# Routing stage of an encoder layer: every query projection one tile later among the expert tiles

**Profiler page.** One profiled execution on the slowest core, in us unless ns is written; L12 is line 12 of the kernel. 1 busy time (PEld: TensorE's weight loads), 2 busy tenths in 40 slices (PEclk: granted clock), 3 DMA queues, 4 the chain that ended last, 5 costly groups with the idle time before them and its releaser, 6 DMA issues.

```text
span 1659.6 us, 26501 instructions
## 1 busy us (share of the span) xinstructions
PE 1602.0 (97%) x8400; PEld 1264.0 (76%) x8400; DVE 1275.8 (77%) x2706; ACT 763.1 (46%) x1199; POOL 915.6 (55%) x709
## 2 busy tenths in 40 slices
PE   7999999989999999999979999999999999999995
PEld 6877745568888878888868777877877787787773
DVE  3886765528888888888638888888888888888887
ACT  5454446543344354555444444444444444444443
POOL 3375140046887890000036677777777777777773
PEclk9999999999999999999999999999999999999998
DMA  5321260075454466777896999999999999999996
GB/s 194 120 71 63 52 203 1 1 242 178 140 184 147 152 197 216 263 245 253 278 378 209 384 366 362 377 372 363 362 387 363 363 371 377 363 362 386 365 356 219
DMA packets 194343, 426.69 MB, mean 257 GB/s; under 512 B 22752, under 2 KB 107488, under 8 KB 194144
## 3 DMA queue, kind: packets, MB, share of 16 engines
q1 hardware_dynamic: 143312, 272.87, 46.2%
q0 software_dynamic: 45056, 134.38, 20.9%
q10 hardware_dynamic: 5904, 18.56, 3.0%
HBM read 389.69 MB, written 36.04 MB: 257 GB/s over the span
## 4 chain that ended last, share of the span: by engine, by line
PE 68%; POOL 3%; DMA 3%; issue 2%; ACT 2%; DVE 1%; SPq 0%; DVEq 0%; ACTq 0%; POOLq 0%
PE psum L2281 21%; PE psum L2268 14%; PE psum L199 13%; PE psum L2270 7%; PE psum L1571 5%; PE psum L2297 3%; PE psum L1782 3%; POOL u_lo_early L1449 1%; DMA u_raw<-in_peer_u 1%; POOL u_lo L1449 1%; ACT wq_hi L1386 1%; DMA acts_first<-gel 1%; POOL wq_lo L1458 0%; DMA wq_raw<-in_w_query 0%; DVE x_sb L2224 0%
## 5 line engine op out<-in xcount | busy, mean ns | idle before, releaser
L2014 POOL DMA_INDIRECT rows<-in_peer_v,row_i x248 | 293.8, 1185 | 106.8 <-issue 62.3
L2014 POOL DMA_INDIRECT spot<-acts_first,spot_i x256 | 281.1, 1098 | 100.2 <-issue 94.0
L2268 PE MATMUL psum<-h2hi,u_hi 128*128 128x512 f32 x1016 | 257.5, 396 | 6.4 <-ACT h2hi L2105 6.4
L2268 PEld LDWEIGHTS psum<-h2hi,u_hi 128*128 128x128 f32 x1016 | 189.7, 189 | 70.7 <-DVE u_lo L2135 13.4
L2083 ACT ACTIVATE gel<-pre 128x256 f32<-128x256 f32 x128 | 53.6, 418 | 344.2 <-DVE pre L2145 338.7
L2281 PE MATMUL psum<-v_hi,w_hi 128*128 128x512 f32 x512 | 202.2, 395 | 2.9 <-DVE w_lo L2158 2.8
L2135 DVE TENSOR_TENSOR u_lo<-u_raw,u_hi 128x1024 fp32r<-128x1024 f32 x126 | 154.4, 1225 | 65.3 <-ACT u_hi L2073 52.8
L2281 PE MATMUL psum<-v_lo,w_hi 128*128 128x512 f32 x512 | 201.9, 394 | 0.0
L2281 PE MATMUL psum<-v_hi,w_lo 128*128 128x512 f32 x512 | 200.3, 391 | 0.0
L2187 DVE SCALAR_TENSOR_TENSOR x_sb<-rows,factor,x_sb 128x512 f32<-128x512 f32 x248 | 184.2, 743 | 0.0
L2140 DVE TENSOR_TENSOR v_lo<-v_raw,v_hi 128x1024 fp32r<-128x1024 f32 x128 | 156.0, 1219 | 7.6 <-ACT v_hi L2078 7.6
(11 more groups left out here) (275 smaller groups left out, 3465.8 us busy)
## 6 DMA issues: line engine op xcount, KB each, us to landing
u_raw<-in_peer_u SPq DMA_DIRECT2D x256, 512.0 KB, 6.1
v_raw<-in_peer_v SPq DMA_DIRECT2D x128, 512.0 KB, 8.5
acts_first<-gel SPq DMA_DIRECT2D x64, 256.0 KB, 3.1
gates<-chunk ACTq DMA_DIRECT2D x32, 512.0 KB, 5.7
g_in<-gates SPq DMA_DIRECT2D x32, 512.0 KB, 4.4
wring<-in_w_in SPq DMA_DIRECT2D x24, 512.0 KB, 3.4
wq_raw<-in_w_query SPq DMA_DIRECT2D x16, 512.0 KB, 4.9
w_out<-in_w_out SPq DMA_DIRECT2D x1, 4096.0 KB, 13.9
```

The lines of the kernel that those rows point to most:

```text
L2014: return pool.indirect_dma_start(dst, None, src, bass.IndirectOffsetOnAxis(ap=index[:, which, column:column + 1], axis=0))
L2268: pe.matmul(bank, u_hi[:, s % 2, k, :], h2hi[:, k, :], start=(k == 0), stop=False)
```

**Old kernel.**

- time, median of 3 runs: 1660.52 us (1658.61 to 1661.81)
- the profiled execution: time, span: 1661.64 us, 1659.6 us
- TensorE busy over the span: 1602.0 us (97%)
- routing stage, TensorE's first tile to the gates' first one-hot: 333.7 to 622.7 us
- one query, 24 matmuls (L1571), on the chain: 5.45 us
- scores of one query, 8 instructions (L1581), on the chain: 0.89 us
- 376 to 481 us: TensorE, VectorE, GpSimd busy: 103.77, 88.20, 75.83 us
- 580 to 623 us: TensorE, VectorE, GpSimd busy: 42.01, 35.75, 41.77 us

**Computes.**

```python
def peer_ffn(h, w_query, sub_keys, u, v):          # h: 512 tokens x 1024
    qp = (h @ w_query).reshape(B, T, PEER_HEADS, 2, PEER_QDIM // 2)      # 8 heads, 2 halves
    s = jnp.einsum('bthcd,hcnd->bthcn', qp, sub_keys).astype(jnp.float32)
    top_s, top_i = lax.top_k(s, PEER_TOPK)         # 16 of 128, per head and half
    cand_s = top_s[..., 0, :, None] + top_s[..., 1, None, :]
    ...
    best_s, pos = lax.top_k(cand_s, PEER_TOPK)     # 16 of 256
    eidx = jnp.take_along_axis(cand_i, pos, axis=-1)
    gate = jax.nn.softmax(best_s, axis=-1)
    ...
        a = jax.nn.gelu(jnp.einsum('nd,ned->ne', xt, ue), approximate=False)
        return jnp.einsum('ne,ned->nd', a * gt, ve)
```

**Modification.** The constant that places the queries goes from 1 to 2. Every query, its scores, the load and the split of the weights two queries ahead, and the products that pick the key numbers on GpSimd move by one tile number. Query 0 stood behind tile 3 and stands behind tile 4; query 15 stood behind tile 48 and stands behind tile 49. The order of the tiles and all the work are the same. Until then the stage's first tiles on TensorE were 2 and 3, query 0, 4; they are now 2, 3, 4, query 0.

```diff
     HC = 2 * PH
     WSLOTS, SSLOTS = 3, 4
-    FIRST_QUERY = 1
+    FIRST_QUERY = 2
```

**Effect.** Run time stayed within half a per cent, up by 0.28%.

The changed kernel takes 1665.82 us as the median of 18 runs (1661.18 to 1670.61); the kernel before, timed again with it, takes 1661.37 us (1657.48 to 1666.79). The ratio is 1.0028, with a 95% interval of 1.0018 to 1.0038: slower by about 4.5 us.

What follows compares the result with a forecast made beforehand. TensorE was taken to bound the kernel, its steady period unchanged. Idle time at the start rising from 6.2 to about 9.4 us loses about 2.5 us, with the end just covered: 1663.0 us, range 1659.5 to 1666.5.

Steps and rivals of the forecast that it cites:

- The main cause: Start of the stage: TensorE idles from 339.43 to 347.88 us, 8.45 us, because tile 4 now stands before query 0.
- Tile 4 cannot come sooner by itself: Start: the first three weight loads and the loads of tiles 4 and 5 keep their order; tile 4 ready at 347.88 us.
- What TensorE gets back: Tiles 4 to 6: Gelu that stopped tile 4 for 2.00 us comes about 1 us earlier; 1.50 us before tile 6 goes.
- The size of the start: TensorE's listed idle time at the start goes from 6.2 to about 9.4 us; about 2.5 us lost, delaying everything behind.
- an allowance for restarts: Start, TensorE: a few tenths of uncertainty at the restarts, stated with the idle sum that gives about 2.5 us lost.
- The end was said to be just covered: End: last scores 2.72 us later in order, VectorE's routing about 5 us later, just covered by its 6.6 us wait.
- The way to slower that the prediction named: Earlier tile 6 load only slows tiles 4 and 5, Gelu still ends at 351.5, VectorE's slack runs out: 4 to 5 us, 1665.

**Why the prediction was right in its direction and short in its size.**

**The main cause was foreseen, and shown.** The change is slower because TensorE stands empty for 8.37 us in front of tile 4, a time that query 0 filled before. The prediction said that with query 0, the first of the 16 query projections, behind tile 4 TensorE would stand empty until that tile, the first to be loaded within the stage, is there, for 8.45 us. Moving query 0 alone made the kernel 1666.05 us, beside 1662.0 before (ratio 1.0023); leaving it in place and moving the other 15 queries made it 1661.37 us (0.9989). One query's place makes nearly the whole slowdown: it was the only work placed there that could run while tile 4 was loaded, cast and its rest taken.

**Tile 4 cannot come sooner by itself: right.** Its load and cast kept their place behind the query weights: the cast began 10.48 us behind the start of tile 2, the stage's first on TensorE, and 10.50 us behind it before the change. With its load and cast put in front of those weights and the first Gelus behind its cast, the same order of queries took 1662.12 us (0.9999).

**What TensorE gets back: too little was expected.** Before, TensorE waited 2.00 us for a Gelu in the middle of tile 4 and 1.50 us in front of tile 6. The prediction expected about 1 us of the first to remain and the second to go. Both went: TensorE's listed idle time from tile 2 to query 1 is 8.37 + 0.18 = 8.55 us instead of 2.53 + 0.18 + 2.00 + 1.50 = 6.21. The Gelu came 1 us earlier, as forecast; the rest of its wait went because tile 4 ran slowly. With the empty time filled by extra matmuls tile 4 ran at its usual pace, and 0.72 us of that wait were left.

**The size of the start fell short by a term that the sum did not have.** The prediction put the loss at 2.5 us, from 3.2 us more idle time and an allowance for restarts; at query 1 it is 3.24 us. The idle time grew by 2.34 us, and tile 4 took 4.38 us instead of 2.72 (1.66 us more, at a granted clock of 0.62 on average). The other 0.76 us came back; we put it down to the restarts, of which there are two fewer, as what is left of the sum. Part of the slow tile is hidden, as its second half would have waited for the Gelu: with the empty time filled by extra matmuls the clock stayed at 1.00, and query 0 came 0.47 us sooner, no more. The loss at query 1 was then 2.77 us, close to the 2.5 forecast. The Trainium skill ("TensorE: Matmul & The Clock Gate", section "What's actually happening") says that TensorE drops to half its clock, 1.2 GHz, after idling. This trace agrees, with 512 columns in 0.43 us behind the empty 8.37 us.

**The end was said to be just covered: right for VectorE's routing chain, not for the first one-hot.** The chain ended 6.5 us later (622.64 us for 616.16; about 5 was forecast), and VectorE still waited 3.0 us (6.6 before) for the chosen lists, from which the one-hots are made, since TensorE's and ScalarE's work ahead of them was late as well. But between query 1 and the gates' first product another 0.54 us was lost, where the prediction had nothing. What ends last there is a subtraction on GpSimd. VectorE's first one-hot comparison ended 0.55 us behind it before (623.67 us behind 623.12) and 0.54 us behind it after (627.79 behind 627.25); and counted from tile 2's start the subtraction ended 3.78 us later than before, just as the product came 3.78 us later. That the comparison took 2.15 us instead of 0.93 is only its earlier start within that subtraction. With the other 15 queries moved alone the same stretch lost 0.69 us, with query 0 moved alone 0.08, so this loss comes with the other 15 queries; why GpSimd is later there is not shown. It is not what made the change slower: with those 15 moved alone the stage was still 0.64 us shorter than before.

**The way to slower that the prediction named did not happen, though its number came near.** It named 1665 us for the case that the earlier load of tile 6 slows tiles 4 and 5, that the Gelu ends no sooner and that VectorE's slack runs out. But tile 4's cast was not late, the Gelus began 1 us sooner (349.89 us for 350.89), and VectorE had 3.0 us left.

**The chances and the whole.** 1663.0 us was forecast, with 0.53 for no change over 0.2% and 0.40 for slower. It came to 1665.82 us, 0.27% above 1661.37 (ratio 1.0028): inside the range, but the likelier of the two did not happen. Of the 2.8 us above the forecast, 0.85 is the kernel before, whose median was 1660.52 us in 3 runs and 1661.37 in 18; 0.74 is the start, 0.54 the end. The stage's 3.78 us in the trace fits the interval of the ratio (1.0018 to 1.0038, or 3.0 to 6.3 us). What is left between 3.78 and 4.45 us is within that interval and is not explained here.

**What to carry to other kernels.**

At the head of a pipelined stage ask what of each engine's work needs no load of this stage, and put independent work, here a query whose weights were already on their way, in front of the first item that does. Its place is not worth the whole time for which that item is late, but that time less the other waits that go with the new order: here TensorE stood empty for 8.37 us, its listed idle time grew by 2.34, and the stage by 3.78. A shift that is free in the steady part must be priced at its first step and at its last one, each from the waits there. Moving the load of the late item forward, here with its cast and the Gelus, was worth as much as moving the work back, within the intervals (ratios 0.9999 and 0.9989), and can be tried apart from it.

**What the runs showed of the hardware that was not expected.**

TensorE's clock: behind the empty 8.37 us tile 4 began at 1.2 GHz (0.43 us for 512 columns) and was back at 0.23 us by its ninth matmul or so. Behind the 4.43 us that TensorE waits when tile 4 is loaded first, the clock was low too (0.62 on average over the tile), but only from behind the tile's first matmul. Behind the 2.53 us that the kernel before waits for its first query, and with 36 extra matmuls in the empty time, it stayed at 1.00. The low clock cost 0.47 us here, and not the 1.66 us that it added to the tile, as a Gelu was in the way of the same tile.

VectorE beside GpSimd: the one-hot comparison of two inputs in SBUF ended 0.55 us behind the end of GpSimd's running subtraction, wherever it had begun in it: 623.67 behind 623.12 us before, 627.79 behind 627.25 after, 630.57 behind 630.02 with query 0 put back; the other three traces show 0.54 to 0.55 us as well. Its length (0.93, 2.15, 2.43 us) is the rest of GpSimd's instruction plus that. The Trainium skill ("SBUF — State Buffer", section "Who interferes with whom") says that an instruction of VectorE with two inputs in SBUF contends with a GpSimd instruction that reads SBUF, and that the order of issue decides which of the two is blocked. These rows agree: GpSimd's subtraction had begun first each time, and VectorE's comparison ended behind it.
